# One 340-wide projection for keys, values, indexer keys, head weights and gate rank in a hybrid block kernel

## The chip, the cores and the metric

The kernel runs on the 8 cores of one Trainium2 chip, every core with its own token block and the same program. The metric is the device time of the slowest core in microseconds (us).

## The reference

One layer of a streaming encoder: `x` is 1024 tokens by 1024 features, normalised (RMSNorm) and multiplied by one combined weight `w_in` whose columns are split between a gated linear attention (GLA) and a sparse attention (DSA) that an indexer steers:

```python
h = rmsnorm(x, norm_mix_pre); proj = h @ w_in
(g_q, g_k, g_v, g_lr, g_r, d_q, d_k, d_v, i_q, i_k, i_w) = jnp.split(proj, offsets, axis=-1)
# widths: 256, 256, 512, 16, 512, 512, 128, 128, 256, 64, 4
g_log = log_sigmoid(g_lr @ gla_gate_w2 + gla_gate_b) / 16
gla_out = gla_mixer(...)                 # chunked linear attention, decays from g_log
i_k = rope(layernorm(i_k, w, b)); i_w = i_w * scale
score = sum over 4 heads of i_w * relu(i_q . i_k)   # 1024 keys for each query
# the 256 best keys per query, softmax attention of d_q over d_k, d_v on those alone
x = x + rmsnorm(concat(gla_out, dsa_out) @ w_out)
x = x + rmsnorm(relu(rmsnorm(x) @ w_ff1) ** 2 @ w_ff2)
```

## The kernel before, in words

Each core owns one block of 128 query tokens (block 7 of its rotated order), but computes keys, values and gates of all eight blocks itself. Every product that must be exact to fp32 is made from two fp32r parts: the operand rounded ("hi", ScalarE, `high`, L817, or with the norm weight `scaled`, L820) and the rest ("lo", VectorE `low`, L1255, or GpSimd `low`, L1110), and three matmuls hi·hi, hi·lo, lo·hi (`three`, L368 to L370). Weights come as chunks of 1 MB (2048 columns on 128 partitions) through three or more raw buffers (`RAW_SLOT`), all issued by SyncE's queue in one written order (`load`, L307); a raw buffer is loaded again when the low part of the chunk in it has been made. The hi and lo parts live in a ring of slots (`SLOT`). No scheduler moves anything: each engine's order is the order of the code in its block, tied to the others by named semaphores.

In order, for the part that the change touches:

- The transposed tokens XT0 to XT3 (1 MB each, two k-tiles each) are split into `xt_hi` and `xt_lo`. Their squares are made on ScalarE (L831) and added on VectorE, and TensorE sums them with a ones column (L483) for the RMS norm; VectorE then makes `mean_sq` (L1299), GpSimd its power -1/2 (`rstd`, L1131).
- A small weight chunk U0 of 116 columns (gate rank three times, indexer key, head weight) is the stationary operand against tokens 512 wide (L418, L421, L422), so its result is transposed: features on partitions. ScalarE copies it out twice, TensorE transposes the copies back to tokens (L449), and VectorE makes the indexer key from it: layer norm, then rotation, L1305 to L1350, which writes `ik_d`.
- The 256 key and value columns of DSA (chunk KD) are multiplied block by block, two k-tiles at a time for blocks 7 to 4 (`late_keys`), and as whole blocks for 3 to 0 between the indexer's steps (`dsa_keys`). ScalarE scales them out (`kv_n`).
- The gates: TensorE multiplies the 116 rows by the second gate weight (`gate_pair`, L476), VectorE scales and adds the bias block by block (`gates`, L1330, eight instructions), ScalarE makes abs, exp and ln, VectorE the log gate (L1360). GpSimd adds blocks up (`later`), TensorE makes running sums (`cum_sums`, L537).
- The indexer query (chunk IQ), rotated on GpSimd into `iq_d`, is transposed (L504), ScalarE copies it (`iq_s`), VectorE subtracts its lower half rows (L1365). `ik_d` is transposed (L508), split (`ik_hi`, `ik_lo`, L1370), and multiplied in two halves (`indexer_logits`, L520, L521). ScalarE's relu and VectorE's weighted sum follow (L1379, L1384), then a minimum with the causal cap (L1389).
- VectorE then searches the threshold of the 256th score bit by bit, 32 steps of compare-and-count (L1396 to L1404), and builds the mask: ties (L1407 to L1415), four of the eight evacuations `at` (L1418), scores (L1420), low part of the rotated keys (`key_lo`, L1424), a last minimum with the cap (L1425), which gives `mask_ready`.
- Beside the search run the GLA parts on the other engines: `gla_keys` (chunk KG, one block is 24 matmuls 256 wide), `weigh` on GpSimd (key times decay, and its low part, L1162, L1164), `token_sums` over the natural tokens XN0 to XN3, and the own block's projections DQ, GQ, GR, GV (L390). GpSimd also rotates the keys (`rotate_keys(4)` between `weigh(4)` and the low part of DQ1, `rotate_keys(0)` after `weigh(0)`), makes the low parts of WO0 and WO1, and waits for the logarithm of the gate branch.
- Then logits, softmax, mixing with `w_out`, and the feed-forward part, 32 chunks of 1 MB.

## Time and profile before

| | us |
|---|---|
| median of 3 runs | 289.8 |
| lowest, highest | 287.8, 290.0 |
| profiled execution | 289.77 |
| its span, first to last instruction, core 3 | 287.9 |
| granted TensorE clock, mean of the 8 cores' figures | 0.99 |

The eight cores' spans lie between 284.3 and 287.9 us. Times in the rows are microseconds from the start of the span of core 3; 1.9 us of the profiled execution's time lie outside its span. A line L368 is line 368 of the kernel before. PE is TensorE's matmul, DVE is VectorE, ACT is ScalarE, POOL is GpSimd, SPq is SyncE's queue, which issues the transfers.

### The profile page before, as it was taken

The numbers are of one execution on the slowest core, as the hardware profiler recorded it, in microseconds if no ns is written. First come the engines' busy times: TensorE is split into PE (matmuls) and PEld (weight loads), VectorE is DVE, ScalarE is ACT, GpSimd is POOL, SyncE is SP. The second block draws the span as 40 slices with busy tenths as digits, with TensorE's granted clock in tenths as the row PEclk, the third lists the DMA queues.
The fourth block names the chain that finished last, engine by engine and source line by source line (L and its number), as shares of the span: only waits on it lengthen the run. The fifth ranks groups of instructions, "written<-read, shape, count | busy, mean of one in ns | idle before, by whom it ended". The sixth has DMA issues, their size and how long they took to land.

```text
span 287.9 us, 3770 instructions; the slowest of 8 cores (284.3 to 287.9 us)
## 1 busy us (share of the span) xinstructions
PE 259.0 (90%) x1452; PEld 219.2 (76%) x1452; DVE 226.2 (79%) x299; ACT 176.4 (61%) x220; POOL 103.2 (36%) x79
## 2 busy tenths in 40 slices
PE   0288999999999989999999989899999999999890
PEld 0166798889899979976488868788888888888670
DVE  0488959998999999999897369993999779676732
ACT  1697524767844624115689839468986876778700
POOL 0000024423978999699995910150000000000001
PEclk9999979999999999999999999999999999999997
DMA  6994984030076425679649532998699999999102
GB/s 131 322 305 143 298 316 156 3 134 15 0 209 230 147 99 195 221 245 293 265 151 300 207 146 86 294 335 308 234 292 332 325 338 328 347 330 319 75 0 74
DMA packets 10218, 61.54 MB, mean 214 GB/s; under 512 B 1636, under 2 KB 2008, under 8 KB 3416
## 3 DMA queue, kind: packets, MB, share of 16 engines
q1 hardware_dynamic: 10200, 61.30, 64.5%
q8 instruction: 11, 0.18, 0.2%
q14 instruction: 7, 0.06, 0.1%
HBM read 60.77 MB, written 0.52 MB: 213 GB/s over the span
## 4 chain that ended last, share of the span: by engine, by line
PE 33%; DMA 20%; DVE 17%; POOL 12%; ACT 11%; issue 5%; SPq 0%; DVEq 0%; POOLq 0%; ACTq 0%
PE ps L368 9%; PE ps L370 9%; PE ps L369 9%; POOL ring_lo L1110 7%; DMA raw<-in_IQ 6%; DMA raw<-in_F_7a 5%; DMA raw<-in_F_5a 5%; DVE more_lo L1255 4%; PE ps L390 4%; DVE ring_lo L1255 3%; DMA raw<-in_XT 3%; ACT ring_hi L817 2%; ACT more_hi L817 2%; ACT prob L977 1%; DVE scores L1425 1%
## 5 line engine op out<-in xcount | busy, mean ns | idle before, releaser
L817 ACT CAST ring_hi<-raw 128x2048 fp32r<-128x2048 f32 (+1 forms) x32 | 59.5, 1880 | 14.3 <-DMA raw<-in_U 5.0
L1255 DVE TENSOR_TENSOR ring_lo<-raw,ring_hi 128x2048 fp32r<-128x2048 f32 (+1 forms) x23 | 51.1, 2238 | 17.7 <-ACT ring_hi L817 17.6
L368 PE MATMUL ps<-ring_hi,xt_hi 128*128 128x256 f32 (+1 forms) x152 | 45.1, 297 | 2.6 <-POOL ring_lo L1110 1.4
L370 PE MATMUL ps<-ring_hi,xt_lo 128*128 128x256 f32 (+1 forms) x152 | 44.6, 293 | 0.0
L369 PE MATMUL ps<-ring_lo,xt_hi 128*128 128x256 f32 (+1 forms) x152 | 44.5, 293 | 0.0
L1110 POOL TENSOR_TENSOR ring_lo<-raw,ring_hi 128x2048 fp32r<-128x2048 f32 x9 | 42.8, 4764 | 0.5 <-ACT ring_hi L817 0.5
L1231 POOL TENSOR_SCALAR stat<-stat 128x1 f32<-128x1 f32 x3 | 2.9, 961 | 109.6 <-ACT sq_junk L1093 87.4
L1396 DVE TENSOR_SCALAR_CACHE_REDUCE junk<-scores,key 128x1024 bf16<-128x1024 f32 x32 | 40.9, 1279 | 1.1
L368 PEld LDWEIGHTS ps<-ring_hi,xt_hi 128*128 128x128 f32 x152 | 29.8, 196 | 3.8 <-POOL ring_lo L1110 1.6
L1255 DVE TENSOR_TENSOR more_lo<-raw,more_hi 128x2048 fp32r<-128x2048 f32 x12 | 27.2, 2289 | 6.9 <-ACT more_hi L817 6.8
L369 PEld LDWEIGHTS ps<-ring_lo,xt_hi 128*128 128x128 f32 x152 | 29.8, 196 | 0.5
L370 PEld LDWEIGHTS ps<-ring_hi,xt_lo 128*128 128x128 f32 x152 | 29.8, 196 | 0.3
L817 ACT CAST more_hi<-raw 128x2048 fp32r<-128x2048 f32 x12 | 22.6, 1908 | 4.8 <-DMA raw<-in_F_5b 3.2
L421 PE MATMUL ps<-xt_hi,ring_hi 128*116 128x512 f32 x16 | 7.5, 471 | 14.4 <-ACT xt_hi L820 14.4
L368 PE MATMUL ps<-ring_hi,ht_hi 128*128 128x512 f32 x40 | 15.8, 394 | 1.0 <-DVE ht_lo L1503 1.0
L368 PE MATMUL ps<-ak_hi,ring_hi 128*128 128x256 f32 x56 | 16.0, 286 | 0.4 <-POOL ak_lo L1164 0.4
L1131 POOL TENSOR_TENSOR rstd<-mean_sq,half_neg 128x8 f32<-128x8 f32 x1 | 1.7, 1655 | 40.4 <-DVE mean_sq L1299 40.4
L368 PE MATMUL ps<-ring_hi,x1t_hi 128*128 128x512 f32 x40 | 16.0, 401 | 0.0
L369 PE MATMUL ps<-ak_lo,ring_hi 128*128 128x256 f32 x56 | 15.8, 283 | 0.0
L370 PE MATMUL ps<-ak_hi,ring_lo 128*128 128x256 f32 x56 | 15.8, 283 | 0.0
L421 PEld LDWEIGHTS ps<-xt_hi,ring_hi 128*116 128x116 f32 x16 | 3.3, 208 | 16.2 <-issue 12.6
L370 PE MATMUL ps<-ring_hi,x1t_lo 128*128 128x512 f32 x40 | 15.6, 391 | 0.0
(272 smaller groups left out, 664.4 us busy)
## 6 DMA issues: line engine op xcount, KB each, us to landing
raw<-in_WO SPq DMA_DIRECT2D x4, 1024.0 KB, 6.4
raw<-in_XT SPq DMA_DIRECT2D x3, 1024.0 KB, 8.5
raw<-in_XN SPq DMA_DIRECT2D x3, 1024.0 KB, 6.0
raw<-in_DQ SPq DMA_DIRECT2D x2, 1024.0 KB, 7.6
w_gr<-in_GR SPq DMA_DIRECT2D x2, 1024.0 KB, 8.2
w_gv<-in_GV SPq DMA_DIRECT2D x2, 1024.0 KB, 8.2
raw<-in_F_0a SPq DMA_DIRECT2D x2, 1024.0 KB, 9.5
raw<-in_F_0b SPq DMA_DIRECT2D x2, 1024.0 KB, 7.2
```

The lines of the kernel that those rows point to most:

```text
L368: pe.matmul(out_ap, a_hi, b_hi, start=first, stop=False, skip_group_check=shared)
L369: pe.matmul(out_ap, a_hi, b_lo, start=False, stop=False, skip_group_check=shared)
L370: return pe.matmul(out_ap, a_lo, b_hi, start=False, stop=last, skip_group_check=shared)
L390: m = pe.matmul(ps[:, bank, :], own_t[:, k, :], w[:, i, :], start=(k == 0), stop=(k == KT - 1))
L421: pe.matmul(ps[0:U0_N, hh, :], u_hi[:, k, :], xt_hi[:, k, cols], start=(k == 0), stop=False)
L817: act.copy(split_of(n)[0], raw_of(n)).then_inc(q["w_hi"], 1)
L977: act.activation(prob[:, h, :], prob[:, h, :], ACT.Exp, bias=p_bias[:, h:h + 1], scale=DSA_DIM ** -0.5, accum_out=p_sum[:, h:h + 1]).then_ ...
L1110: pool.tensor_tensor(lo, raw_of(n), hi.bitcast(F32), ALU.subtract).then_inc(q["low_g"], 1)
L1231: link(pool.tensor_scalar(stat[:, a:a + 1], stat[:, a:a + 1], b, EPS, ALU.add, ALU.add))
L1255: dve.tensor_tensor(lo, raw_of(n), hi.bitcast(F32), ALU.subtract).then_inc(q["low_v"], 1)
L1396: link(dve.tensor_scalar(junk[:], scores[:], thr, None, ALU.is_ge, ALU.add, accum_out=count[:]))
L1425: dve.tensor_tensor(scores[:], scores[:], cap[:], ALU.min).then_inc(q["mask_ready"], 1)
```

## The change

Chunks U0 and KD are gone. In their place are KU0 to KU3, two k-tiles each of 340 columns: key and value (256), indexer key (64), head weight (4), gate rank (16). Tokens are now the stationary operand for all of them, one PSUM bank per block, so nothing has to be turned back. Blocks 7 to 1 go as XT arrives, block 0 afterwards, since its bank first holds the sums of squares.

- Loads: w_pre rides at the end of KU0, XT0 comes in two halves, no XT waits for a raw buffer, and XN0 is loaded ahead of the cap. The four small row vectors are joined into two transfers.
- The gate's rank columns are scaled by VectorE (`g_nat`), parted by ScalarE and GpSimd (`g_parts`, with two columns of ones for the bias), transposed (L480 of the changed kernel), copied (`g_s`) and multiplied by the second gate weight with the bias in it. VectorE's eight `gates` instructions go; ScalarE's abs and VectorE's log gate read the product from PSUM, and the second log gate is made ahead of the third head's logits.
- `gla_keys` of blocks 7 to 3 now stand between the indexer's stages, and all `dsa_keys` are gone from there. The indexer query's low part is made on GpSimd (`iq_parts`), the low part of KG on VectorE ahead of the indexer key, that of XN0 on GpSimd ahead of the search.
- Beside the search: `rotate_keys(4)` stands after `weigh(0)`; the low parts of WO0, WO1, WO2 stand one step later each on GpSimd, WO0 behind `mask_ready`; all eight `at` evacuations are ScalarE's; GV goes to bank 4; transposes of `own_gla` and the first half of the state stand ahead of `logits(0)`, the GLA output ahead of the first turned probabilities.

VectorE between the indexer key and the search, before (`iq_s` is the indexer query, L1255 the low part of chunk KG, L1330 the gates):

```order
L1350 TENSOR_TENSOR ik_d<-ik_c,ik_sq 128x16x32
L1330 SCALAR_TENSOR_TENSOR gate<-ps,rstd,gate_b_sb 128x256 [waits gates_ready] x4
L1365 TENSOR_TENSOR iq_s<-ps,iq_s 64x512 [waits iq_t_hi]
L1255 TENSOR_TENSOR ring_lo<-raw,ring_hi 128x2048 [waits w_hi]
L1370 TENSOR_TENSOR ik_lo<-ps,ik_hi 128x512 [waits ik_t_hi] x2
L1360 SCALAR_TENSOR_TENSOR gate<-gate,decay 128x1024 [waits gate_log]
L1379 TENSOR_SCALAR scores<-relu_s,iw 128x512 [waits idx_relu]
```

And in the changed kernel:

```order
L1354 TENSOR_TENSOR ik_d<-ik_c,ik_sq 128x16x32 [waits z_ready,v_chain]
L1354 TENSOR_TENSOR ik_d<-ik_c,ik_sq 128x16x32
L1361 SCALAR_TENSOR_TENSOR gate<-ps,decay 128x1024 [waits gate_log]
L1371 TENSOR_TENSOR ik_lo<-ps,ik_hi 128x512 [waits ik_t_hi] x2
L1361 SCALAR_TENSOR_TENSOR gate<-ps,decay 128x1024 [waits gate_log]
L1380 TENSOR_SCALAR scores<-relu_s,iw 128x512 [waits idx_relu]
```

Six instructions (four gates, the query's low part, the low part of KG) are gone from between the key and its low part; the second log gate now stands ahead of the scores.

GpSimd around the end of the search, before (L1110 is the low part of a weight chunk, here WO0 and WO1):

```order
L1202 TENSOR_TENSOR own_gla<-own_gla,k_n 128x256 x2
L1205 MEMSET qdec_bd 128x512 [waits kg_ready]
L1206 MEMSET qfull_bd 128x512
L1207 MEMSET attn_m 128x512
L1110 TENSOR_TENSOR ring_lo<-raw,ring_hi 128x2048 [waits w_hi] x2
L1211 TENSOR_TENSOR r_neg<-r_neg,r_log 128x512 [waits silu_log]
```

And in the changed kernel:

```order
L1211 TENSOR_TENSOR own_gla<-own_gla,k_n 128x256 x2
L1214 MEMSET qdec_bd 128x512 [waits kg_ready]
L1215 MEMSET qfull_bd 128x512
L1216 MEMSET attn_m 128x512
L1117 TENSOR_TENSOR ring_lo<-raw,ring_hi 128x2048 [waits w_hi,mask_ready]
L1220 TENSOR_TENSOR r_neg<-r_neg,r_log 128x512 [waits silu_log]
```

One low part instead of two stands there, and it waits for VectorE's mask.

The diff, cut to its core:

```diff
+KU_IK, KU_IW, KU_GLR, KU_N = 256, 320, 324, 340
-CHUNKS = ["U0", "XT0", "KD", "XT1", "XT2", "XT3", "IQ", "KG", "XN0", "DQ0", "XN1", "DQ1", "GQ", "XN2", "XN3",
+CHUNKS = ["XT0", "XT1", "XT2", "XT3", "IQ", "KG", "XN0", "DQ0", "XN1", "DQ1", "GQ", "XN2", "XN3",
...
 @block.sync
-            sp.dma_start(w_pre[:], t_in["w_pre"]).then_inc(q["pre_in"], 16)
-            for n in ("U0", "XT0", "KD", "XT1", "XT2"):
-                load(n)
+            for j in range(4):
+                landed = q["ku_in0"] if j == 0 else raw_landed(f"XT{j}")[0]
+                sp.dma_start(raw_ku[:, j, 0:2 * KU_N + (KT if j == 0 else 0)], t_in[f"KU{j}"]).then_inc(landed, 16)
+                if j == 0:
+                    sp.dma_start(raw_of("XT0")[:, 0:S], t_in["XT0"][:, 0:S]).then_inc(q["first_in"], 16)
+                    sp.dma_start(raw_of("XT0")[:, S:2 * S], t_in["XT0"][:, S:2 * S]).then_inc(q[f"raw_in{RAW_SLOT['XT0']}"], 16)
+                else:
+                    load(f"XT{j}")
...
 @block.tensor
+            def ku_high(k, blocks):
+                if k % 2 == 0:
+                    pe.wait_ge(q["ku_lo"], k // 2 + 1)
+                pe.wait_ge(q["xt_hi_done"], k + 1)
+                for p in blocks:
...
+                    pe.matmul(ps[:, p, 0:KU_N], xt_hi[:, k, cols], ku_hi[:, k, :], start=(k == 0), stop=False,
...
+                    pe.matmul(ps[:, p, 0:KU_N], xt_hi[:, k, cols], ku_lo[:, k, :], start=False, stop=False,
...
+            for j in range(4):
+                ku_high(2 * j, TOKEN_BLOCKS)
+                ku_high(2 * j + 1, TOKEN_BLOCKS)
+                if j == 3:
...
+                    m.then_inc(q["sums_used"], 1)
+                ku_low(2 * j, TOKEN_BLOCKS)
+                ku_low(2 * j + 1, TOKEN_BLOCKS)
+            pe.wait_ge(q["mean_ready"], 1)
+            for k in range(KT):
+                ku_high(k, (0,))
+                ku_low(k, (0,))
...
+            gla_keys(7, 4, KT)
+            gla_keys(6)
+            pe.wait_ge(q["iq_parts"], 1)
...
+                    elif h == 2:
+                        pe.wait_ge(q["g_ready"], 2)
...
             indexer_logits(0)
-            dsa_keys(0)
+            gla_keys(4)
             indexer_logits(1)
-            pe.wait_ge(q["kd_evac"], 6)
-            gla_keys(7)
-            pe.wait_ge(q["z_ready"], 8)
+            gla_keys(3)
...
 @block.gpsimd
-                pool.wait_ge(q["kd_evac"], NB - b0)
+                pool.wait_ge(q["kd_evac"], NB)
...
             weigh(4)
-            rotate_keys(4)
             low("DQ1")
...
             weigh(0)
+            rotate_keys(4)
             rotate_keys(0)
...
+            pool.wait_ge(q["mask_ready"], 1)
             low("WO0")
-            low("WO1")
...
 @block.vector
-            dve.wait_ge(q["a_used"], OWN)
-            for t in range(4, KT):
-                dve.tensor_scalar(at[:, t, :], ps[:, 4 + t // 2, (t % 2) * 256:(t % 2 + 1) * 256], w_pre[:, t:t + 1], None,
-                                  ALU.mult).then_inc(q["at_bottom_done"], 1)
```

## Rows read from the trace of the kernel before

**Rows 1.** Stretches: busy us (instructions) PE, PEld, DVE, ACT, POOL; clock, DMA share, GB/s.

```profile
36.00:73.00 37.00, 34.77 (x252) 32.87 (x253) 31.40 (x45) 21.34 (x30) 13.55 (x15) 0.95 0.32 121
...
103.00:144.00 41.00, 40.50 (x248) 32.49 (x249) 38.26 (x80) 15.69 (x21) 36.58 (x30) 1.00 0.67 231
...
188.00:288.00 100.00, 92.00 (x420) 75.12 (x418) 73.05 (x48) 67.84 (x62) 5.24 (x4) 0.98 0.78 260
```

**Rows 2.** DMA issues: size, us from issue to landing.

```profile
raw<-in_XT SPq DMA_DIRECT2D x3, 1024.0 KB, 8.5
...
raw<-in_KD SPq DMA_DIRECT2D x1, 1024.0 KB, 11.0
...
raw<-in_U SPq DMA_DIRECT2D x1, 464.0 KB, 5.9
```

**Rows 3.** PE in order of time: start us, us, instruction, idle before.

```profile
12.59 0.75 PE L421 MATMUL ps<-xt_hi,ring_hi 128*116 128x512 f32 x1 [12.59 <-ACT xt_hi L820]
...
13.56 0.63 PE L421 MATMUL ps<-xt_hi,ring_hi 128*116 128x512 f32 x1
13.99 0.63 PE L422 MATMUL ps<-xt_hi,ring_lo 128*116 128x512 f32 x1
...
19.25 0.39 PE L421 MATMUL ps<-xt_hi,ring_hi 128*116 128x512 f32 x1
19.48 0.40 PE L422 MATMUL ps<-xt_hi,ring_lo 128*116 128x512 f32 x1
...
35.83 1.95 PE L483 MATMUL ps<-tab,sq 128*128 128x1 f32 x16
...
42.68 0.28 PE L369 MATMUL ps<-ring_lo,xt_hi 128*128 128x256 f32 x1
42.80 0.28 PE L370 MATMUL ps<-ring_hi,xt_lo 128*128 128x256 f32 x1
```

**Rows 4.** The same view, the stretch behind the sums of squares.

```profile
38.00:41.00 3.00, 3.00 (x16) 3.00 (x16) 2.34 (x2) 0.59 (x1) 0.00 (x0) 0.50 0.95 392
```

**Rows 5.** DVE in order of time, indexer key to the search.

```profile
46.84 0.17 DVE L1323 TENSOR_SCALAR ik_stat<-ik_stat 128x8 f32<-128x8 f32 x1
...
53.43 1.71 DVE L1350 TENSOR_TENSOR ik_d<-ik_c,ik_sq 128x512 f32<-128x512 f32 x2
55.07 1.65 DVE L1330 SCALAR_TENSOR_TENSOR gate<-ps,rstd,gate_b_sb 128x256 f32<-128x256 f32 x4
56.75 0.69 DVE L1365 TENSOR_TENSOR iq_s<-ps,iq_s 64x512 fp32r<-64x512 f32 x1
57.47 2.29 DVE L1255 TENSOR_TENSOR ring_lo<-raw,ring_hi 128x2048 fp32r<-128x2048 f32 x1
59.80 1.29 DVE L1370 TENSOR_TENSOR ik_lo<-ps,ik_hi 128x512 fp32r<-128x512 f32 x2
...
72.13 1.56 DVE L1389 TENSOR_TENSOR scores<-scores,cap_sb 128x1024 f32<-128x1024 f32 x1
```

**Rows 6.** DVE in order of time, end of the search to the mask.

```profile
129.90 0.21 DVE L1404 TENSOR_SCALAR key<-key,reject 128x1 int32<-128x1 int32 x1
...
137.54 1.66 DVE L1418 TENSOR_SCALAR at<-ps,w_pre 128x256 f32<-128x256 f32 x4
...
141.43 1.29 DVE L1424 TENSOR_TENSOR key_lo<-ps,key_hi 128x512 fp32r<-128x512 f32 x2 [0.88 <-ACT key_hi L962]
142.64 3.81 DVE L1425 TENSOR_TENSOR scores<-scores,cap_sb 128x1024 f32<-128x1024 f32 x1
```

**Rows 7.** POOL in order of time, beside the search and behind it.

```profile
73.09 9.60 POOL L1110 TENSOR_TENSOR ring_lo<-raw,ring_hi 128x2048 fp32r<-128x2048 f32 x2 [0.48 <-ACT ring_hi L817]
...
133.02 2.72 POOL L1126 TENSOR_TENSOR kv_n<-kv_n,key_rot 128x256 f32<-128x256 f32 x1
...
140.83 10.11 POOL L1110 TENSOR_TENSOR ring_lo<-raw,ring_hi 128x2048 fp32r<-128x2048 f32 x2
```

**Rows 8.** SyncE's queue: the load that waits for the low part of WO0.

```profile
145.40 0.33 SPq L307 DMA_DIRECT2D raw<-in_WO  x1
```

565 lines of the change are left out of this document (274 added, 291 removed).

## The prediction

> **What bounds the kernel now.** I read the busy time by stretches first. From 103 to 144 us TensorE is busy 40.5 of 41 us and VectorE 38.3; in the feed-forward part, 188 to 288, TensorE is busy 92 of 100 us and the DMA engines 0.78 of the time [rows 1]. So no engine alone sets the end: a front part in which tokens are projected and the indexer key is made, a middle in which VectorE searches for 32 steps while TensorE and GpSimd do the gated attention, and a tail that starts when the mask is there and has a length of its own. Time is won only where the mask comes earlier, and only if TensorE has done its other work by then too.
>
> Then the order of time on VectorE. The statistics of the indexer key end at 47.0 us, the key `ik_d` at 55.1, its low part at 61.1, the minimum with the cap, behind which the search starts, at 73.7 [rows 5]. The search ends at 130.1. Behind it come, among others, four `at` evacuations of 1.66 us together, a wait of 0.88 us for the rotated keys, and a minimum of 3.81 us that ends at 146.45, the mask [rows 6]. The same minimum took 1.56 us ahead of the search [rows 5]. GpSimd runs low parts of weights from 140.83 on, two in 10.11 us [rows 7], and the load that waits for the first of them is issued at 145.40 [rows 8]: the minimum ended one microsecond after that low part did.
>
> **The front part: TensorE.** Tokens 512 wide start every 0.23 us (19.25, 19.48), keys 256 wide every 0.12 us (42.68, 42.80) [rows 3]; 340 columns on the line between the two are 0.12 + 84/256 x 0.11 = 0.156 us. The new stage has 8 blocks x 8 k-tiles x 3 = 192 of them, 30.0 us. It replaces 48 wide ones (11.0 us), 192 narrow ones (23.0 us), and eight transposes and some small ones on either side: 4 us less work. What matters is when the last block is done, since the second half of the indexer key needs it.
>
> The start: TensorE starts at 12.59 us, released by the scaled XT0 [rows 3]. XT0 lands 8.5 us after its issue behind 464 KB, KD another 3 us later (11.0 after an issue 0.4 us later) [rows 2], so 1 MB is about 3 us. Now 352 KB and the first 512 KB stand ahead instead of 464 KB and 1 MB: 628 KB less, 1.8 us; one scaling of 1024 columns instead of two, 1.1 us less; one issue less, 0.4. TensorE starts at 9.3.
>
> The first matmuls start every 0.43 us (13.56, 13.99), the later ones every 0.23 [rows 3]: the spacing of 1.2 GHz, then of 2.4. It changed somewhere ahead of 19.25; I take 6 us of it from the start. The same again costs 3.0 us. The sums of squares take 1.95 us [rows 3], and in the 3 us behind them the granted clock was 0.50 [rows 4], the 1.2 GHz level, which costs some 1.8 us of work here. After XT0 no XT is late for TensorE: one pair of k-tiles is 6.6 us of matmuls, and lands in about 4. Sum: 9.3 + 30.0 + 3.0 + 1.95 + 1.8 = 46.05 for the last block.
>
> Then VectorE scales the second half (0.65 us) and makes its statistics (two reductions, three 256-wide operations or less, two tiny ones: 2.3 us, half of the 512-wide time of 0.69 [rows 5] and a little for each). They end at 49.0 against 47.0: **+2.0 us**. From there to `ik_d` the instructions are the same, 8.1 us, and the new wait for the gate product there ends some 5 us earlier by my walk through the queues: 0. Bounds of the front: -1.5 (no half clock behind the sums, data as early as the bytes allow) to +6 (the 1.2 GHz spacing twice as long, or gate parts late).
>
> **The front part: indexer.** From `ik_d` to its low part passed 5.95 us, of which 1.65 + 0.69 + 2.29 = 4.6 were four gates, the query's low part and the low part of KG on VectorE [rows 5]. All of it goes. What is late next is the handover: half a block of KG keys, four transposes, ScalarE's copy, then the low part (1.3): 3.9 us. **-2.0 us**. From the low part to the start of the search passed 12.6 us, with two log gates among it. One moves into cover, the other now holds up the third head's logits by some 1.5 us: 11.8. **-0.8 us**. Bounds -4 to +2. The first low part of XN0 (4.8 us, 9.60 for two [rows 7]) moves to GpSimd's idle time there and is cleared before the running sums are added. So the search starts 0.8 us earlier, at 72.9.
>
> **Behind the search.** The `at` evacuations leave VectorE: **-1.66**. The wait for the keys (0.88) goes if the keys are turned in time: **-0.88**. The minimum runs with GpSimd idle, which now waits for the mask with the low part of WO0: 3.81 to 1.56, **-2.25** [rows 5, 6]. Together -4.8; bounds -5 and, with none of the last two, -1.7.
>
> The Trainium skill ("SBUF — State Buffer", Who interferes with whom) says that VectorE with two SBUF inputs and GpSimd reading SBUF take one pair of ports in turn, for whole instructions. The 3.81 us beside 1.56, ended just behind the low part, agrees. By that rule the change also adds such meetings, if GpSimd's key rotations run late into the instructions behind the search; that is the second rival.
>
> Does the rest follow? TensorE loses four KG blocks (24 x 0.12 = 2.9 us each, 11.5 us) from the stretch behind the start of the search, and gains waits for GpSimd. GpSimd's chain from the low part of XN0 to the last key rotation took 62.6 us with its waits, 73.09 to 135.74 [rows 7]. Now XN0's 4.8 us are gone from it and it starts 0.8 earlier: the keys are rotated at 130. VectorE wants their high part when the mask's other parts are done: search end 129.3, then the 10.45 us of before (130.11 to 140.56, its wait not counted) less 1.66, at 138.1. So 8 us are left for TensorE's GV0, the transposes and ScalarE's copy, and it has the first state half to do as well, which by my walk ends near 138. It is a close race for TensorE; the low part ends at 139.4, the mask comes at 140.9 instead of 146.45. **-5.6 us in all.**
>
> The tail is worked as a shift: the copies of `own_gla` leave the softmax's path on ScalarE, a gain, the fourth logits wait some 1 us more, GpSimd still does one low part (now WO1) ahead of the GLA norm, and F1's second chunk, whose buffer waits for WO1, lands some 4 us ahead of its use. I take 0; bounds -1.5 to +2. In the feed-forward part loads are released by buffers, at 260 GB/s [rows 1]; where they are, it shifts whole.
>
> **Sum.** 2.0 + 0 - 2.0 - 0.8 - 4.8 + 0 = -5.6. Against the profiled execution, 289.77: 284.2 us. It lies by the median of the runs (289.8), so the forecast is 284.2. Less than 1% is about what a measurement can't tell from no change.
>
> **Rivals.**
> 1. *The front is later and eats the gain* (TensorE at 1.2 GHz spacing for 6 us more, +3.0 us). Against it: from 19.25 on the spacing was full until the sums. 284.2 + 3.0 = 287.2: within 1%.
> 2. *GpSimd is late.* The rotation of four blocks moved behind the last weighing; where each low part waits for its high part, which waits for a ring slot that TensorE frees, 2 us each of five, the keys are turned at 138, VectorE waits for them and its last minimum meets GpSimd's products (a single 256-wide product took 2.72 us at 133 us [rows 7]). Then only the 1.66 and 0.8 us are left, some is lost again: 288.5. For it: GpSimd was busy 36.6 of 41 us [rows 1]. Against it: one low part less.
> 3. *The feed-forward part doesn't shift*: its 32 MB come when the memory gives them. For it: DMA share 0.78. Against: the rate stands at 260 GB/s where XT came at 1 MB in 3 us. 289.5.
> 4. *Slower: the clock falls in the gaps.* TensorE now has about 9 us of waits between 73 and 138 us, where it had none (granted clock 1.00 at 40.5 of 41 busy [rows 1]). If those gaps bring the 1.2 GHz level as the thin stretch at 36 to 38 us did, and half of the remaining 50 us of matmuls run at it, TensorE's list ends 25 us later, less the 9 us of waits that it fills: 138 + 16 = 154, 8 us behind the old mask, less 2 for what is caught up: 296. It decides from 6 us of work at the lower level on, for as much slack the old mask leaves. Against it: the waits are spread over a dozen places, most of them below 1.5 us by my walk, and nowhere as thin as the sums of squares.
>
> The Trainium skill ("TensorE: Matmul & The Clock Gate", Why this matters for your kernels) warns of idle gaps between bursts of matmuls, as they bring the clock down. The row at 0.50 shows that it can fall in mid-kernel; whether my gaps are enough no row shows.
>
> **Chances.** Forecast 0.62 (own range 281 to 286.5), rival 1 0.11, rival 2 0.08, rival 3 0.06, rival 4 0.13. Faster by over 1% (below 286.9): the forecast and a sliver of rival 1, 0.64. Within 1%: 0.23. Slower by over 1%: rival 4, 0.13. The range takes the forecast's far end at the front's lower bound, 280, and reaches to 290.5, past rivals 1 to 3.
>
> **What would show it.** Matmuls 340 wide every 0.156 us, the first at 9 to 10 us, the last of block 0 near 46; the search's first step at 73; the last minimum near 1.6 us with GpSimd idle, ended at 141; TensorE waits behind the first state half; granted clock 0.50 only behind the sums. Wrong would be: the search later than 75, key low parts that wait for ScalarE's copies, clock below 0.9 between 80 and 138, or feed-forward waits for DMA that grow.

## The result and the profile after

| | before | changed |
|---|---|---|
| runs, us | 288.15 median (287.81 to 290.04) | 284.44 and 285.89 |
| profiled execution, us | 289.77 | 284.44 |
| ratio | | 0.9875, 95% interval 0.9826 to 0.9925 |
| `core`: median span of a core, all runs | 285.3 | 281.8 |

The changed kernel is 1.25% faster by the means of its two and before's five runs, about 3.6 us; the forecast had 5.6. The interval reaches from 0.75 to 1.75%: faster is shown, faster by over 1% not quite. In some executions one or more pairs of cores show a lower granted clock over a long stretch: they are left out of every comparison (three of the changed kernel's five runs, whose median of 300.05 therefore says nothing of the change), and of e6 to e9 and e12 below, which have no other executions (e12: 290.6 to 309.5 us), I read only the spans of the other cores, against before's 285.1 to 285.3 in each set of runs.

The page of the changed kernel (engines, granted clock in 40 slices, the chain that ended last by engine):

```profile
span 282.7 us, 3685 instructions; the slowest of 8 cores (279.7 to 282.7 us)
...
PE 257.0 (91%) x1404; PEld 220.1 (78%) x1404; DVE 218.8 (77%) x294; ACT 177.5 (63%) x227; POOL 104.0 (37%) x82
...
PEclk9999999999999999999997899999999999999998
...
PE 70%; POOL 8%; ACT 8%; DVE 7%; issue 3%; DMA 2%; DVEq 0%; POOLq 0%; SPq 0%; ACTq 0%
```

TensorE is still the engine of the end, and the clock row now has two slices below 9 ahead of its last (7 and 8, from 148 us on). The time by stretches of core 3 shows it closer; the columns are length, then busy time of PE, PEld, DVE, ACT, POOL, then granted clock, DMA share, GB/s:

```profile
36.00:41.00 5.00, 5.00 (x37) 5.00 (x38) 3.53 (x3) 0.00 (x0) 3.04 (x1) 1.00 0.46 154
73.00:103.00 30.00, 28.24 (x196) 25.98 (x196) 28.18 (x71) 15.34 (x29) 22.09 (x14) 1.00 0.40 141
103.00:140.00 37.00, 35.25 (x187) 25.84 (x186) 33.41 (x67) 18.16 (x31) 31.49 (x30) 1.00 0.69 227
140.00:148.00 8.00, 8.00 (x38) 6.45 (x37) 6.22 (x16) 6.24 (x12) 4.56 (x3) 1.00 0.49 152
148.00:152.00 4.00, 0.44 (x3) 0.03 (x1) 3.70 (x5) 1.65 (x3) 3.22 (x2) 0.94 0.22 90
152.00:158.00 6.00, 5.67 (x26) 5.67 (x27) 0.39 (x1) 0.74 (x2) 5.99 (x3) 0.50 0.01 3
```

What answers to [rows 1] and [rows 4]: 35.25 of 37 us are busy at clock 1.00 in the stretch ahead of the mask, and behind the sums of squares the clock is 1.00, where before it was 0.50. New is a hole: 0.44 us of work between 148 and 152 us, and six microseconds at 0.50, the 1.2 GHz level, behind it. From 152 to 158 us four of the eight cores stand at 0.50, the others at 0.62 to 0.74.

TensorE, the front, what answers to [rows 3] (start, duration, engine, line, operation, tiles; in brackets the wait and who ended it):

```profile
9.15 0.62 PE L429 MATMUL ps<-ring_hi,xt_hi 128*128 128x340 f32 x1 [9.15 <-ACT xt_hi L810]
...
14.95 0.33 PE L429 MATMUL ps<-ring_hi,xt_hi 128*128 128x340 f32 x1
...
18.38 0.32 PE L429 MATMUL ps<-ring_hi,xt_hi 128*128 128x340 f32 x1
18.54 0.32 PE L431 MATMUL ps<-ring_lo,xt_hi 128*128 128x340 f32 x1
```

```profile
43.36 0.31 PE L438 MATMUL ps<-ring_hi,xt_lo 128*128 128x340 f32 x1
43.51 0.28 PE L384 MATMUL ps<-ring_hi,xt_hi 128*128 128x256 f32 x1
```

The first matmul starts at 9.15 us (9.3 predicted), they stand 0.28 us apart up to 14.95 and 0.156 us from there on (0.156 predicted), and the last of block 0 is followed at 43.51 by the indexer query's projection; 46.05 was predicted.

VectorE, the front, what answers to [rows 5]:

```profile
41.63 0.22 DVE L1322 TENSOR_SCALAR iw<-ps,rstd 128x4 f32<-128x4 f32 x1 [1.55 <-POOL rstd L1135]
...
47.07 0.17 DVE L1334 TENSOR_SCALAR ik_stat<-ik_stat 128x4 f32<-128x4 f32 x1
...
53.60 1.82 DVE L1354 TENSOR_TENSOR ik_d<-ik_c,ik_sq 128x512 f32<-128x512 f32 x2
...
57.55 1.29 DVE L1371 TENSOR_TENSOR ik_lo<-ps,ik_hi 128x512 fp32r<-128x512 f32 x2 [1.00 <-ACT ik_hi L911]
...
68.65 1.23 DVE L1388 TENSOR_TENSOR scores<-scores,cap_sb 128x1024 f32<-128x1024 f32 x1
```

The statistics of the key end at 47.24, `ik_d` at 55.42, its low part at 58.84, the minimum with the cap at 69.88: against before +0.2, +0.3, -2.25 and -3.8 us. In front of the first half of the key VectorE waits 1.55 us for GpSimd's power:

```profile
37.96 3.63 POOL L1135 TENSOR_TENSOR rstd<-mean_sq,half_neg 128x8 f32<-128x8 f32 x1 [3.15 <-DVE mean_sq L1303]
```

GpSimd from the key rotation on, what answers to [rows 7]; then VectorE and TensorE around the mask and behind it, what answers to [rows 6]:

```profile
126.63 1.19 POOL L1128 TENSOR_TENSOR kv_n<-kv_n,key_rot 128x256 f32<-128x256 f32 x1
...
137.44 4.62 POOL L1117 TENSOR_TENSOR ring_lo<-raw,ring_hi 128x2048 fp32r<-128x2048 f32 x1 [3.49 <-DVE scores L1420]
...
148.78 2.44 POOL L1226 TENSOR_TENSOR v_lo<-kv_n,v_hi 128x1024 fp32r<-128x1024 f32 x1 [4.22 <-ACT v_hi L1010]
151.18 1.10 POOL L1229 TENSOR_SCALAR_AFFINE_SELECT attn_m<-attn_m 128x512 f32<-128x512 f32 x1
```

```profile
134.94 1.29 DVE L1419 TENSOR_TENSOR key_lo<-ps,key_hi 128x512 fp32r<-128x512 f32 x2
136.15 1.21 DVE L1420 TENSOR_TENSOR scores<-scores,cap_sb 128x1024 f32<-128x1024 f32 x1
139.31 1.22 DVE L1426 CUSTOM_DVE_ANT_0 prob<-ps,scores 128x1024 f32<-128x1024 f32 x1 [1.95 <-PE ps L386]
...
149.13 2.64 DVE L1433 TENSOR_SCALAR prob<-prob,p_inv 128x1024 f32<-128x1024 f32 x1
```

```profile
134.14 3.62 PE L620 MATMUL ps<-w_gv,at 128*128 128x256 f32 x16
137.41 0.58 PE L384 MATMUL ps<-key_hi,q_hi 128*128 128x512 f32 x1
...
144.82 3.61 PE L620 MATMUL ps<-w_gv,at 128*128 128x256 f32 x16
152.33 2.07 PE L675 MATMUL ps<-v_own,attn_m 128*128 128x128 f32 x8 [3.89 <-POOL attn_m L1229]
154.19 1.91 PE L679 MATMUL ps<-s_in,qfull_bd 128*128 128x128 f32 x8
155.90 2.66 PE L669 MATMUL ps<-tab,prob 128*128 128x128 f32 x12
```

The keys are rotated by 127.8 us, VectorE waits for nothing between the search and the mask, the last minimum takes 1.21 us beside 3.81, and the mask is there at 137.4 instead of 146.45: 9 us earlier. But the first logits are not there: TensorE is in the first state half until 137.4, and VectorE waits 1.95 us. And behind the second state half TensorE stands 3.89 us until GpSimd has masked `attn_m`; GpSimd made `v_lo` first, for whose high part it had waited itself. (`attn_m` is the gated attention's own block, masked by GpSimd's select; `v_lo` the low part of the values; `p_inv` the inverse sum of the softmax.) In the kernel before the same pieces lay under TensorE's work, and it waited for none of them (core 3, TensorE and GpSimd):

```profile
155.87 3.72 PE L629 MATMUL ps<-w_gv,at 128*128 128x256 f32 x16
159.43 1.47 PE L679 MATMUL ps<-tab,prob 128*128 128x128 f32 x12
```

```profile
156.63 2.36 POOL L1217 TENSOR_TENSOR v_lo<-kv_n,v_hi 128x1024 fp32r<-128x1024 f32 x1 [3.23 <-ACT v_hi L996]
158.94 0.64 POOL L1220 TENSOR_SCALAR_AFFINE_SELECT attn_m<-attn_m 128x512 f32<-128x512 f32 x1
```

To see where the nine microseconds went I took the same events on all eight cores of each profiled execution. The table has medians over the cores, in us behind the start of the search (the end of the minimum with the cap); the first column is that start in us from the start of the span. `prob_hi` is the high part of the turned probabilities, `mix_hi` that of the rows that `w_out` multiplies, `relu_h` ScalarE's first relu in the feed-forward part.

| kernel | search starts | mask | first masked logits | fourth | probabilities ready | first `prob_hi` | first `mix_hi` | first `relu_h` |
|---|---|---|---|---|---|---|---|---|
| before | 73.4 | 72.8 | 72.8 | 77.4 | 82.9 | 86.4 | 95.0 | 121.2 |
| changed | 69.7 | 67.5 | 69.1 | 74.8 | 81.6 | 86.8 | 95.1 | 121.3 |

The mask comes 5.3 us earlier behind the start of the search, and at `prob_hi` nothing of it is left. What the change won is what its front won: 3.8 us by these two executions. The one of before started late, though: a kernel with the same front (b1 below) starts its search at 72.3, eleven with the changed front (the changed kernel and e1 to e3, e6 to e12) start it at 69.1 to 70.3, so some 3 us. The feed-forward part gives the rest (91.5 to 91.1 us from `relu_h` to the end).

### The profile page after: what moved, and what is told of

Same layout as the page of the kernel before. It is cut to its first block, busy times and chain, and to the rows that moved or that the text cites. A ratio compares the mean times of both kernels' runs of the same rounds, so it can differ in the third digit from the quotient of the medians.

```text
span 282.7 us, 3685 instructions; the slowest of 8 cores (279.7 to 282.7 us)
## 1 busy us (share of the span) xinstructions
PE 257.0 (91%) x1404; PEld 220.1 (78%) x1404; DVE 218.8 (77%) x294; ACT 177.5 (63%) x227; POOL 104.0 (37%) x82
## 4 chain that ended last, share of the span: by engine, by line
PE 70%; POOL 8%; ACT 8%; DVE 7%; issue 3%; DMA 2%; DVEq 0%; POOLq 0%; SPq 0%; ACTq 0%
PE ps L384 15%; PE ps L386 14%; PE ps L385 14%; PE ps L429 4%; PE ps L431 4%; PE ps L406 4%; PE ps L438 4%; POOL ring_lo L1117 2%; DVE more_lo L1265 2%; DMA raw<-in_XT 2%; PE ps L532 2%; ACT ring_hi L807 2%; DVE ring_lo L1265 2%; POOL ak_lo L1176 1%; POOL ak L1174 1%
## 5 line engine op out<-in xcount | busy, mean ns | idle before, releaser
L807 ACT CAST ring_hi<-raw 128x2048 fp32r<-128x2048 f32 x30 | 56.4, 1909 | 5.6 <-DMA raw<-in_F_6b 2.5
L1265 DVE TENSOR_TENSOR ring_lo<-raw,ring_hi 128x2048 fp32r<-128x2048 f32 x21 | 47.6, 2286 | 7.7 <-ACT ring_hi L807 7.6
L1117 POOL TENSOR_TENSOR ring_lo<-raw,ring_hi 128x2048 fp32r<-128x2048 f32 x9 | 41.7, 4635 | 10.8 <-ACT ring_hi L807 6.1
L429 PE MATMUL ps<-ring_hi,xt_hi 128*128 128x340 f32 x64 | 21.9, 346 | 9.2 <-ACT xt_hi L810 9.2
L384 PE MATMUL ps<-ring_hi,xt_hi 128*128 128x256 f32 (+1 forms) x88 | 26.4, 301 | 1.0 <-ACT ak L810 1.0
L386 PE MATMUL ps<-ring_hi,xt_lo 128*128 128x256 f32 (+1 forms) x88 | 25.7, 292 | 0.0
L385 PE MATMUL ps<-ring_lo,xt_hi 128*128 128x256 f32 (+1 forms) x88 | 25.7, 292 | 0.0
L431 PE MATMUL ps<-ring_lo,xt_hi 128*128 128x340 f32 x64 | 21.7, 343 | 0.0
L385 PEld LDWEIGHTS ps<-ring_lo,xt_hi 128*128 128x128 f32 x88 | 16.8, 191 | 0.3
L386 PEld LDWEIGHTS ps<-ring_hi,xt_lo 128*128 128x128 f32 x88 | 16.8, 190 | 0.3
```

Source lines behind the costliest of these rows:

```text
L384: pe.matmul(out_ap, a_hi, b_hi, start=first, stop=False, skip_group_check=shared)
L385: pe.matmul(out_ap, a_hi, b_lo, start=False, stop=False, skip_group_check=shared)
L386: return pe.matmul(out_ap, a_lo, b_hi, start=False, stop=last, skip_group_check=shared)
L429: pe.matmul(ps[:, p, 0:KU_N], xt_hi[:, k, cols], ku_hi[:, k, :], start=(k == 0), stop=False, skip_group_check=True)
L431: pe.matmul(ps[:, p, 0:KU_N], xt_hi[:, k, cols], ku_lo[:, k, :], start=False, stop=False, skip_group_check=True)
L807: act.copy(split_of(n)[0], raw_of(n)).then_inc(q["w_hi"], 1)
```

## The experiments

The theory after this reading: the front's gain is real and reaches the end; the gain between search and mask is real too, and is lost in the handovers behind it, above all in the wait for `attn_m` and the clock that falls behind it. The rivals: TensorE had so much to do ahead of the logits that an early mask is worth nothing anyway; or the order of the gated output and the turned probabilities, which the change swapped, is the cause. `core` below is the median span of a kernel's cores, as in the last row of the first table, and an event time is a median over the cores unless a core is named.

**e1_probs_first**: the changed kernel, first 12 turned probabilities ahead of the gated output on TensorE, as before the change.

```diff
+            pe.wait_ge(q["attn_evac"], 1)
+            pe.wait_ge(q["masked"], 4)
+            pe.wait_ge(q["p_norm"], 4)
+            for kt in range(3):
+                turn_probs(kt)
             pe.wait_ge(q["attn_masked"], 1)
             pe.wait_ge(q["s_evac"], 1)
...
             m.then_inc(q["o_ready"], 1)
-            pe.wait_ge(q["attn_evac"], 1)
-            pe.wait_ge(q["masked"], 4)
-            pe.wait_ge(q["p_norm"], 4)
-            for kt in range(3):
-                turn_probs(kt)
```

> Changed kernel with one edit: the first three turned probability groups go back ahead of the GLA output on TensorE. Theory W (the mask's nine microseconds are lost in TensorE's wait for the masked GLA attention, 3.9 us, and in the 1.2 GHz level behind it): the turned probabilities start at about 152 us instead of 155.9, the wait goes to 3 us or less, the time falls by 2 to 4 us against the changed kernel. Rival P (the port pair: VectorE's last product with the inverse sum took 2.64 us because GpSimd's low part of V ran; the probabilities can't be turned earlier): under 1 us. Rival C (only the clock matters): the gap stays, since nothing can be turned before 151.8 us, so the 1.2 GHz level stays and the gain is under 1.5 us.

Measured: 282.48 us, ratio 0.9783 (0.9757 to 0.981), core 278.9: 2.9 us under the changed kernel. `prob_hi` starts 82.8 us behind the search's start, 4.0 earlier. TensorE, core 2:

```profile
152.75 2.80 PE L669 MATMUL ps<-tab,prob 128*128 128x128 f32 x12 [3.48 <-DVE prob L1434]
155.34 1.91 PE L681 MATMUL ps<-v_own,attn_m 128*128 128x128 f32 x8
```

The gap is hardly shorter, since VectorE's last product with `p_inv` is late too, and the clock falls on this core as well (12 transposes in 2.80 us, 1.50 in e2); but it is the probabilities that come first behind it. Theory W's gain, then, but not its wait of 3 us or less. On core 0 the same wait of 3.48 us stands, and the 12 transposes behind it take 1.50 us: there the clock didn't fall.

**b1_out_first**: the same swap the other way round, in the kernel before.

```diff
-            for kt in range(3):
-                turn_probs(kt)
             pe.wait_ge(q["attn_masked"], 1)
             pe.wait_ge(q["s_evac"], 1)
...
             m.then_inc(q["o_ready"], 1)
+            for kt in range(3):
+                turn_probs(kt)
```

> Kernel before with the changed kernel's order of the two groups on TensorE: GLA output ahead of the first three turned probability groups. Theory W: in the kernel before, the state came out at 160.2 us and the masked attention at 159.6, while the turned probabilities started at 159.4, so the swap costs what TensorE waits, about 1 us, plus the output's 2 us in front: 0 to 2.5 us slower than before, no stretch at 0.50. Rival S (the order as such costs 3 us or more, wherever the mask is): 3 to 5 us slower.

Measured: 290.17 us, ratio 1.007 (1.0045 to 1.0094), core 287.0 beside 285.3. `relu_h` starts 123.1 us behind the search's start instead of 121.2. So the swap costs 1.9 us with nothing else changed, within theory W's 0 to 2.5, and TensorE's clock stays at 1.00 on all eight cores there. It is a part of the loss, in either kernel.

**e2_select_first**: the changed kernel, with GpSimd's select ahead of the values' low part.

```diff
+            pool.wait_ge(q["attn_evac"], 1)
+            pool.affine_select(out=attn_m[:], ...).then_inc(q["attn_masked"], 1)
             pool.wait_ge(q["v_hi_done"], 1)
             pool.wait_ge(q["masked"], 4)
             pool.tensor_tensor(v_lo[:], ...).then_inc(q["v_lo_done"], 1)
-            pool.wait_ge(q["attn_evac"], 1)
-            pool.affine_select(out=attn_m[:], ...).then_inc(q["attn_masked"], 1)
```

> Changed kernel with one edit on GpSimd: the selection of the GLA attention goes ahead of the low part of V, behind which it stood though it doesn't need it. Theory W: the masked attention is ready near 145.5 us instead of 152.3, TensorE does the GLA output from 149.7 on (when the state is out) and turns probabilities from 152 on; the wait falls from 3.9 us to 1.5 or less, the granted clock of 150 to 157 us is 1.00, the time falls by 3 to 4 us. Rival P: the probabilities come no earlier than 152, so the gain is what lies between 152 and 155.9, 3.9 us at most, and the clock gives nothing. Rival C: gain 4 us or more, since gap and level both go.

Measured: 280.72 us, ratio 0.9732 (0.9709 to 0.9756), core 277.8: 4.0 us under the changed kernel, by one instruction in another place. TensorE of core 3, and two stretches of its windows (length, PE busy, clock, DMA share, GB/s):

```profile
151.34 1.13 PE L675 MATMUL ps<-v_own,attn_m 128*128 128x128 f32 x8 [1.36 <-ACT s_in L1014]
152.30 1.06 PE L679 MATMUL ps<-s_in,qfull_bd 128*128 128x128 f32 x8
153.47 1.50 PE L669 MATMUL ps<-tab,prob 128*128 128x128 f32 x12
```

```profile
148.00:152.00 4.00, 2.64 (x16) 1.00 0.54 219
152.00:158.00 6.00, 5.27 (x40) 1.00 0.01 4
```

The wait is 1.36 us, now for ScalarE's copy of the state, and the clock stays at 1.00. The eight and the twelve small matmuls take 1.13, 1.06 and 1.50 us; in the changed kernel they took 2.07, 1.91 and 2.66. Of the 4.4 us by which `prob_hi` comes earlier, 2.5 are the shorter wait, and most of the rest is these shorter matmuls. The total lies where theory W (3 to 4 us) and rival C (4 or more) meet, so it doesn't part the two; rival P, by which the clock gives nothing, is out.

The Trainium skill ("TensorE: Matmul & The Clock Gate", Why this matters for your kernels) tells one to avoid idle gaps between bursts of matmuls, since the clock falls behind them. The trace agrees on core 3: 0.50 behind the 3.89 us, 1.00 behind the 1.36 us. It isn't so each time: in e1 the clock of core 0 is 1.00 behind a wait of 3.48 us.

**e3_all_tail**: both edits, and the first state half moved from ahead of the first logits to behind the fourth.

```diff
-            state(0)
             pe.wait_ge(q["key_lo_done"], 2)
...
             logits(3)
+            state(0)
             state(1).then_inc(q["s_ready"], 1)
```

> Both edits together, and the first half of the GLA state moved from ahead of the first logits to behind the fourth. Theory W plus T (TensorE was last at the mask: its first logits were ready at 139.3 us, the mask at 137.4): logits start at 136.2, the first masked logits at 137.5 instead of 139.3, the last ones at about 144.3; TensorE has 7 us of state work to fill the wait, so no gap and clock 1.00 up to the turned probabilities. The time falls by 4 to 6 us against the changed kernel. If TensorE wasn't last at the mask: as the better one of the two single edits, 3 us.

Measured: 281.46 us, ratio 0.9744 (0.9718 to 0.977), core 278.0: no better than e2, and under the 4 to 6 us that I expected against the changed kernel. With the state half gone there, TensorE has nothing to do while the keys are made. Core 1:

```profile
136.77 0.47 PE L384 MATMUL ps<-key_hi,q_hi 128*128 128x512 f32 x1 [1.99 <-ACT gla_k_t L985]
...
137.71 0.63 PE L384 MATMUL ps<-key_hi,q_hi 128*128 128x512 f32 x1
```

A wait of 1.99 us, and behind it the 512-wide matmuls stand 0.43 us apart instead of 0.23. Core 7 has the same wait and keeps 1.00. The first masked logits come no earlier than in e2 (69.3 and 69.1 us behind the search's start). No run has the two edits of e1 and e2 without the move, so the total doesn't say what the move alone costs.

**e7_at_on_vector**: e2, with four `at` evacuations back on VectorE between the search and the mask.

```diff
-            pe.wait_ge(q["at_done"], 8)
+            pe.wait_ge(q["at_bottom_done"], 4)
             state(0)
...
-            for t in range(KT):
+            for t in range(4):
                 scaled(at[:, t, :], ...)
...
+            dve.wait_ge(q["a_used"], OWN)
+            for t in range(4, KT):
+                dve.tensor_scalar(at[:, t, :], ...).then_inc(q["at_bottom_done"], 1)
             link(dve.scalar_tensor_tensor(out=scores[:], in0=scores[:], scalar=-MASK, in1=ties[:], ...))
```

> The kernel of e2_select_first with four of the eight at evacuations back on VectorE, between the search and the mask, as before the change. The mask comes 1.6 us later (4 x 0.47 us less the handovers). Theory S (TensorE is last at the mask by about 2 us: VectorE waited 1.95 us for the first logits in the changed kernel and 2.47 us in e2): the wait in front of the first masked logits shrinks from 2.5 to about 0.9 us, and the time is within 0.4 us of e2 (280.7). Rival M (the mask sets the end, as my prediction had it): the time rises by 1.66 us to 282.3.

Measured: core 278.9 (24 cores), 1.1 us above e2; mask +1.6, first masked logits +1.8, `relu_h` +1.8 us. Theory S falls, and the size is rival M's, but not its mechanism: the first masked logits still start 1.8 us behind the mask. TensorE's last piece ahead of the logits, the first state half, itself waits 0.7 to 1.6 us for the `at` that VectorE now makes late. The way to the end leads from `at` through TensorE, not through the mask.

**e8_both_late**: e7, and GpSimd doesn't wait for the mask ahead of WO0's low part.

```diff
-            pool.wait_ge(q["mask_ready"], 1)
             low("WO0")
```

> As e7_at_on_vector, and GpSimd no longer waits for the mask before the low part of WO0, as before the change. That low part then starts at about 134 us and runs beside the last minimum. If the port between VectorE and GpSimd is what made the minimum 3.8 us, it is 3 us or more again here, and the mask comes 1.66 + 2.2 = 3.9 us later than in e2. Theory S: about 2.2 to 2.5 us of it is covered by TensorE being last, so the time is 1.4 to 1.9 us above e2: 282.1 to 282.6. Rival M: 3.9 us above, 284.6. If the low part is done early and the minimum stays near 1.2 us: as e7.

Measured: core 281.4 (16 cores), 3.6 us above e2; mask +4.6, first masked logits +3.7, `relu_h` +3.7 us: again near M's size (3.9). VectorE, GpSimd and TensorE of core 6:

```profile
133.22 1.66 DVE L1416 TENSOR_SCALAR at<-ps,w_pre 128x256 f32<-128x256 f32 x4
134.79 4.27 DVE L1418 SCALAR_TENSOR_TENSOR scores<-scores,ties 128x1024 f32<-128x1024 f32 x1
...
140.30 1.21 DVE L1423 TENSOR_TENSOR scores<-scores,cap_sb 128x1024 f32<-128x1024 f32 x1
```

```profile
133.46 4.52 POOL L1117 TENSOR_TENSOR ring_lo<-raw,ring_hi 128x2048 fp32r<-128x2048 f32 x1
```

```profile
135.02 3.69 PE L620 MATMUL ps<-w_gv,at 128*128 128x256 f32 x16 [1.52 <-DVE at L1416]
140.44 0.50 PE L384 MATMUL ps<-key_hi,q_hi 128*128 128x512 f32 x1 [1.73 <-DVE key_lo L1422]
```

The low part ran into the sum with the ties and not into the minimum: 4.27 us instead of 1.23, ended 1.1 us behind GpSimd's. TensorE waits twice for what VectorE makes in this stretch, 1.52 us for `at` and 1.73 us for `key_lo`. So moving `at` is worth 1.8 us at `relu_h` and the added wait for the mask 2.0, both by what VectorE hands to TensorE; the first masked logits start 0.7 us behind the mask even here. What a last minimum of 3.8 us would cost by itself, behind `key_lo`, no run shows.

**e4_filler**: e2, with the gated keys of block 4 behind the second half of the indexer's logits.

```diff
             indexer_logits(0)
-            gla_keys(4)
             indexer_logits(1)
+            gla_keys(4)
             gla_keys(3)
```

> The kernel of e2_select_first, with the gated keys of block 4 (24 matmuls, 2.9 us of TensorE) moved from between the two halves of the indexer's logits to behind the second. The medians over the cores of e2 are 69.8 us for the start of the search and 139.0 us for the first masked logits, 69.2 us apart. Theory F (TensorE's waits between the two, some 3.5 us of them from 73 to 140 us, take the block in, since they come from GpSimd's chain of weighings): the search starts 0.9 us earlier, the 69.2 us stay, and the time falls by 0.9 us against e2, to a ratio of 0.970. Rival L (TensorE's list from the start of the search to the first logits is what lasts 69.2 us): the search starts 0.9 us earlier, but the first masked logits come 69.2 + 2.9 = 72.1 us behind it, and the time is 2.0 us above e2, ratio 0.980.

Measured: 281.36 us, ratio 0.9741 (0.9706 to 0.9776), core 278.1 beside 277.8. The search starts 0.4 us earlier, the first masked logits come 70.7 us behind it instead of 69.1, `relu_h` 118.3 instead of 116.8. Neither theory: of 2.9 us of matmuls TensorE takes 1.3 into its waits, 1.6 lengthen its list. Where the change has it, the block takes 1.6 us off the list behind; the 0.4 us that it costs the search are less than the 0.7 by which two executions of the same front differ, and in the whole time the two kernels can't be told apart (0.9741 and 0.9732).

**e6_s_in_first**: e2, and ScalarE copies the state ahead of `v_hi` and the gate's exponential.

```diff
+            act.wait_ge(q["s_ready"], 1)
+            act.copy(s_in[:], ps[:, 3, :]).then_inc(q["s_evac"], 1)
             act.wait_ge(q["key_roped"], 2)
             act.copy(v_hi[:], kv_n[:, :, P:256]).then_inc(q["v_hi_done"], 1)
             act.wait_ge(q["silu_sum"], 1)
             act.activation(r_neg[:], r_neg[:], ACT.Exp, scale=-1.0).then_inc(q["silu_exp"], 1)
-            act.wait_ge(q["s_ready"], 1)
-            act.copy(s_in[:], ps[:, 3, :]).then_inc(q["s_evac"], 1)
```

> Changed kernel with GpSimd's select moved ahead of the values' low part (the edit of e2_select_first), and now ScalarE also copies the state s_in before it makes v_hi and the last exponential of the gate. In e2 TensorE waited 1.36 us for s_in behind the second state half, and the last product with p_inv took 2.66 us instead of 0.75 beside GpSimd's v_lo. Theory T (the tail is a chain of handovers between the end of the second state half and the first product of probabilities): TensorE's wait falls to some 0.6 us, v_lo starts behind the last p_inv product, which takes 0.75 us again, the first product of probabilities with values comes about 1 us earlier, the time is 0.7 to 1.2 us under e2 (280.7), so 279.5 to 280.0. Rival V (the values' low part, now made 1 us later, is what that product waits for): the wait for prob_lo turns into one for v_lo, the time is within 0.4 us of e2.

Measured: core 278.9 (8 cores), 1.1 above e2. TensorE of core 2:

```profile
147.52 1.13 PE L675 MATMUL ps<-v_own,attn_m 128*128 128x128 f32 x8 [0.77 <-ACT s_in L1010]
...
159.15 0.66 PE L697 MATMUL ps<-tab,o_gla 128*128 128x128 f32 x4 [2.06 <-DVE o_gla L1454]
```

The wait for the state is 0.77 us, all products with `p_inv` take 0.75 us, and `prob_hi` comes 0.9 us earlier (81.5 and 82.4). But TensorE then waits 2.06 us for `o_gla` (the gated output behind its norm and gate), and `relu_h` is 2.1 us later (118.9 and 116.8). Not rival V, in mechanism or size: it isn't `v_lo` that is waited for but what GpSimd does behind it. The clock has a part in it too: on this core it is 0.50 from 160 to 163 us, just behind that wait, and 1.00 from 158 to 163 us in e10 below, where the wait is 0.78 us.

**e9_half_state**: e6, with half of the first state half behind the fourth logits.

```diff
-            def state(half):
-                for t in range(4 * half, 4 * half + 4):
+            def state(t0, t1):
+                for t in range(t0, t1):
...
-            state(0)
+            state(0, 2)
...
             logits(3)
-            state(1).then_inc(q["s_ready"], 1)
+            state(2, KT).then_inc(q["s_ready"], 1)
```

> As e6_s_in_first, and TensorE does only half of the first state half (8 matmuls, 1.8 us) ahead of the first logits, the other half behind the fourth logits with the second state half. Theory S: the first masked logits come 1.4 us earlier (TensorE would be level with the mask and not 2.5 us behind it), its wait ahead of the logits stays below 0.6 us and the granted clock stays 1.00 from 103 to 148 us, where e3 with all of that half moved had a wait of 1.99 us and 0.95. The time is 0.5 to 1.4 us under e6, since the probabilities are ready earlier while the second state half ends when it did. Rival P (behind the logits TensorE's own list to the end of the state sets the start of the output, whatever comes first): within 0.4 us of e6. Rival C (any wait of TensorE there brings the clock down): clock below 0.98 in 103 to 148 us and a time above e6.

Measured: core 280.2 (10 cores). The clock is 1.00 from 103 to 150 us and the first masked logits come 0.9 us earlier (68.2 and 69.1), `prob_hi` 0.9 later than in e6 (82.4): TensorE's own list to the end of the state, with the gated output ahead of the probabilities, sets it. Rival P's mechanism, though 1.3 us above e6 and not within its 0.4.

**e10_v_low_s_in** and **e11_v_low_vector**: e6 and e2, with `v_lo` on VectorE behind its last product.

```diff
-            pool.wait_ge(q["v_hi_done"], 1)
-            pool.wait_ge(q["masked"], 4)
-            pool.tensor_tensor(v_lo[:], ...)
             normalise(3)
+            dve.wait_ge(q["v_hi_done"], 1)
+            dve.wait_ge(q["masked"], 4)
+            dve.tensor_tensor(v_lo[:], ...)
```

> As e6_s_in_first (ScalarE copies the state before v_hi), and the low part of the values is made by VectorE behind its last product with p_inv, not by GpSimd. In e6 the first high part of the probabilities came 1 us earlier than in e2 behind the start of the search, but the gated output o_gla came 1.2 us later, since v_lo (2.5 us on GpSimd) had moved into the way of the gate's product there; so nothing was won. Theory G (that is the cause): with v_lo gone from GpSimd all four products take 0.75 us, the first prob_hi comes 82.0 us or less behind the start of the search (82.5 in e2), o_gla no later than 88.8 behind it, and the median span of an undisturbed core is 0.7 to 1.5 us under e2's 277.8. Rival N (another chain sets the end of the tail there, ScalarE's or the prob low parts): within 0.4 us of e2.

> The kernel of e2_select_first with the low part of the values made by VectorE behind its last product with p_inv, ScalarE's order as in e2. The last product takes 0.75 us, not 2.66 us, so this shows what the meeting of VectorE and GpSimd is worth alone. If the product was what the turned probabilities waited for: they come up to 1.9 us earlier. If TensorE's own output of the gated part, held up by s_in (1.36 us), stands in front of them anyway: at most 0.3 us. I expect the second, and a time 0 to 0.4 us under e2.

Measured: e10 ratio 0.9711 (0.9668 to 0.9754), core 276.9; e11 280.2 us, ratio 0.9702 (0.9663 to 0.974), core 276.6. Theory G holds: in e10 `prob_hi` comes at 81.5 and `o_gla` 88.2 us behind the search's start, 0.6 us under e2 at `relu_h` and 0.9 in the span. In e11 I was wrong on the size, 0.8 us under e2 at `relu_h` and 1.2 in the span, where I expected 0.4 at most: `prob_hi` comes only 0.3 us earlier, as expected, but the gate's product is no longer behind 2.5 us of `v_lo` on GpSimd, and `o_gla` comes 0.8 us earlier.

**e12_half_probs**: e11, with half of the first state half behind the fourth logits, and the turned probabilities ahead of the gated output: the diffs of e11, e9 (without e6's) and e1 together.

> The kernel of e11_v_low_vector with two more edits of TensorE's order: half of the first state half (8 matmuls, 1.8 us) stands behind the fourth logits instead of ahead of the first, and the first 12 turned probabilities stand ahead of the gated output. In e11 the probabilities are ready at 149.4 us (median of the cores), TensorE's state ends at about 148.2 and it then waits 1.36 us for ScalarE's copy of it, so the first prob_hi comes 82.1 us behind the start of the search. Theory H (TensorE's order between the end of the state and the probabilities is worth the wait plus the gated output's 1.9 us): the probabilities are ready 1.2 us earlier, at the time the state ends; TensorE turns them while ScalarE copies the state; the first prob_hi comes 80.6 to 81.0 us behind the start of the search, and the time is 0.8 to 1.5 us under e11: ratio 0.965 to 0.968. Rival O (the gated output, now later by the 1.5 us of turning, makes o_gla and its transposes late, as in e6): within 0.4 us of e11, ratio 0.969 to 0.972.

Measured: core 275.6 (44 cores) beside e11's 276.6; `prob_hi` 79.6 (80.6 to 81.0 expected) and `relu_h` 115.0 us behind the search's start, 116.0 in e11. TensorE of core 4:

```profile
143.92 5.34 PE L620 MATMUL ps<-w_gv,at 128*128 128x256 f32 x24
149.12 1.50 PE L669 MATMUL ps<-tab,prob 128*128 128x128 f32 x12
150.46 1.06 PE L681 MATMUL ps<-v_own,attn_m 128*128 128x128 f32 x8
```

No wait between the state and the turned probabilities, and none behind them. Theory H. The same two moves that brought nothing or a loss in e3 and e9 bring 1.0 us here, where `v_lo` is out of GpSimd's way and some of the state is still there to fill the wait for the keys; which of the two moves brings it, no run tells apart. By `core` it is 6.2 us under the changed kernel and 9.5 under before. The fastest kernel with a whole time to show is e11, 0.9702 of before.

## Why the prediction was right and wrong

The forecast was 284.2 against 289.8, a ratio of 0.981; measured are 0.9875 and 284.4 to 285.9 us. Two large errors cancel in part: the front brought some 3 us more than forecast, the tail lost 5.4. That the total lies in the range is luck. That 284.44 lies so near 284.2 has a further reason that is no merit either: the sum starts from an execution of before of 289.77 us, and the median of five is 288.15.

*Start of TensorE, 9.3, and the spacing, 0.156*: as measured (9.15, 0.156), and the 1.2 GHz spacing lasted 5.8 of the 6 us that I took. (464 + 1024 - 352 - 512 KB are 624 and not 628, which changes nothing.)

*1.8 us for the half clock behind the sums*: it didn't come, on any of the eight cores. I had taken one core's 0.50 for a property of the sums. In the trace of before cores 0, 4, 5 and 6 kept 1.00 there. Which difference between the two fronts decides wasn't tried.

*Statistics of the key, +2.0*: +0.2 on core 3. The last block is there 2.5 us earlier than predicted, and 0.8 of that is lost again: VectorE starts the first half at 41.63, behind GpSimd's power of 3.63 us, and the second follows without a gap.

*`ik_d` to its low part, -2.0, and on to the search, -0.8*: -2.53 and -1.56. The mechanism was right (the low parts and gates that stood there are gone), the size too small; by which part of it, no run told apart. In all the front brought 3.8 us on core 3, about 3 by the medians, where 0.8 stood.

*Behind the search, -4.8*: -5.3, on core 3 and by the medians. All three terms came: `at` 1.66, the keys' wait 0.88, the minimum 2.6 instead of 2.25. In e7 and e8, which undo the first and the third, they are worth 1.8 and 2.0 us at `relu_h`. The Trainium skill ("SBUF — State Buffer", Who interferes with whom), by which an instruction of VectorE with two inputs in SBUF or in a two-port mode and one of GpSimd that reads SBUF lock each other out for the whole instruction, agrees with e8: the instruction of 1.23 us took 4.27 and ended 1.1 us behind the low part beside it. It agrees in the tail too: a product with `p_inv` took 2.64 us beside `v_lo` and 0.75 in e11, without it.

*The race at the mask*: I called it close and let the mask win; TensorE's state half ended at 137.4 where I had 138, but the mask came 3.5 us earlier than I had it, and TensorE lost by 1.6 us (medians; 1.95 on core 3). Is an early mask worth nothing then? e7 and e8 show that what VectorE makes on the way to it, `at` and `key_lo`, has to be early, since TensorE waits for both. Of the mask itself they don't: in every run with the changed front the first masked logits start 0.7 us or more behind it.

*The tail, 0 (bounds -1.5 to +2)*: this is the step that failed. From the mask to `relu_h` it takes 53.8 us instead of 48.4, +5.4, the whole gain between search and mask. Of that 1.6 are the race, 1.1 the fourth logits, 1.3 the probabilities, whose last product runs beside `v_lo`, 1.7 the wait for `attn_m` and the 1.2 GHz level behind it (all by the medians), and 0.3 come back later. The wait of the fourth logits I had named, at some 1 us, but set a gain on ScalarE against it that doesn't show. I had written the tail as a shift, and named its copies and its loads, but never walked through the one block that the change swapped there, the gated output ahead of the turned probabilities. Before, TensorE's second state half and its transposes covered GpSimd's `v_lo` and select; now TensorE stands and waits for the select. One look at GpSimd's order, `v_lo` before select, with the mask earlier, would have shown it. e2 gives 4.0 us of the whole time back, 4.5 at `relu_h`.

*The feed-forward part shifts whole*: yes, and it is 0.4 us shorter by the medians (1.9 on core 3). Rival 3 is out.

*Rival 4, the clock falls in the gaps*: not in the stretch where I put it (1.00 from 73 to 148 us, with 3.5 us of waits in pieces of 0.9 and less), but behind it, after the one long wait. As a mechanism it was there, over some 6 us of TensorE's time on core 3 and not over half of 50 us of matmuls, as the rival had it. Rival 2, GpSimd late with the keys, is out: they were 2 us earlier than predicted. Rival 1 is out: the low clock at the start was no longer.

## What to carry to other kernels

When a change brings one engine's result earlier, walk every queue behind it in its new order: the gain lasts only as far as the first handover that another engine still does in the old one, and here a 1.1 us select behind a 2.4 us low part took 4 of the 5 us. Count the swapped blocks of a diff as terms of their own, even those far from what the change is about. And if a wait ahead of many matmuls can't be removed, leave some independent matmuls for it: with half of the first state half ahead of the logits (e9, e12) the first masked logits came 68.2 us behind the search's start, with all of it (e2) 69.1, with none (e3) 69.3.
